# Stacked high and low parts for the gate's second product and the last state update

**Trace summary.** The page is one execution under the profiler, slowest core; times in us unless marked ns, Lnnn a source line. Parts: engine busy times, 40 slices in busy tenths (PEclk is TensorE's granted clock), DMA queues, the critical chain, the costliest instruction groups (busy, mean ns, idle before and its releaser), DMA issues.

```text
span 1907.6 us, 35423 instructions
## 1 busy us (share of the span) xinstructions
PE 1886.9 (99%) x15111; PEld 1843.2 (97%) x15111; DVE 1039.8 (55%) x1204; ACT 803.8 (42%) x1083; POOL 371.2 (19%) x461
## 2 busy tenths in 40 slices
PE   8999999999999999999999999999999999999997
PEld 8999999998999999999999999999999999999997
DVE  6656455564555644565466875444444454444555
ACT  5643445434454345543354553333333333333331
POOL 3430203202032120321116421001100010001400
PEclk9999999999999999999999999999999999999998
DMA  6654765447654576545654555555555555555542
GB/s 190 209 152 147 244 211 157 146 152 245 209 159 151 157 242 209 157 144 180 219 178 160 173 171 167 169 166 165 169 166 166 166 166 166 166 166 166 167 162 88
DMA packets 176725, 331.11 MB, mean 174 GB/s; under 512 B 11172, under 2 KB 30096, under 8 KB 176440
## 3 DMA queue, kind: packets, MB, share of 16 engines
q1 hardware_dynamic: 160680, 290.56, 49.1%
q10 hardware_dynamic: 10400, 19.81, 3.0%
q0 software_dynamic: 5488, 18.48, 2.9%
HBM read 307.38 MB, written 21.38 MB: 172 GB/s over the span
## 4 chain that ended last, share of the span: by engine, by line
PE 96%; DVE 2%; DMA 1%; ACT 0%; issue 0%; POOL 0%; POOLq 0%; ACTq 0%; DVEq 0%
PE bank L410 29%; PE bank L412 29%; PE bank L411 29%; PE gbank L673 2%; PE gbank L470 1%; PE gbank L686 1%; PE bank L436 1%; DVE w_lo L390 0%; DMA S<-in_state_gla 0%; DMA x_small<-in_meta 0%; PE gbank L657 0%; DMA out<-S 0%; PE gbank L825 0%; PE bank L442 0%; PE gbank L550 0%
## 5 line engine op out<-in xcount | busy, mean ns | idle before, releaser
L390 DVE TENSOR_TENSOR w_lo<-raw,w_hi 128x1024 fp32r<-128x1024 f32 x544 | 711.5, 1310 | 805.6 <-ACT w_hi L385 804.7
L385 ACT ACTIVATE w_hi<-raw 128x1024 fp32r<-128x1024 f32 x544 | 574.1, 1058 | 912.7 <-PE bank L412 910.3
L410 PE MATMUL bank<-x_hi,w_hi 128*128 128x288 f32 (+2 forms) x3008 | 896.2, 298 | 0.7 <-DVE w_lo L390 0.7
L411 PE MATMUL bank<-x_lo,w_hi 128*128 128x288 f32 (+2 forms) x3008 | 892.1, 297 | 0.0
L412 PE MATMUL bank<-x_hi,w_lo 128*128 128x288 f32 (+2 forms) x3008 | 890.0, 296 | 0.4 <-issue 0.4
L410 PEld LDWEIGHTS bank<-x_hi,w_hi 128*128 128x128 f32 x3008 | 566.4, 188 | 10.8 <-issue 8.2
L411 PEld LDWEIGHTS bank<-x_lo,w_hi 128*128 128x128 f32 x3008 | 566.3, 188 | 3.2 <-issue 1.9
L412 PEld LDWEIGHTS bank<-x_hi,w_lo 128*128 128x128 f32 x3008 | 565.6, 188 | 0.6 <-issue 0.6
L410 PE MATMUL bank<-f_hi,w_hi 128*128 128x288 f32 x1280 | 379.1, 296 | 0.6 <-issue 0.6
L412 PE MATMUL bank<-f_hi,w_lo 128*128 128x288 f32 x1280 | 379.6, 297 | 0.0
L411 PE MATMUL bank<-f_lo,w_hi 128*128 128x288 f32 x1280 | 373.5, 292 | 0.0
(11 more groups left out here) (324 smaller groups left out, 1076.3 us busy)
## 6 DMA issues: line engine op xcount, KB each, us to landing
raw<-in_w SPq DMA_DIRECT2D x256, 512.0 KB, 3.6
raw<-in_w_in SPq DMA_DIRECT2D x224, 512.0 KB, 3.6
out<-S ACTq DMA_DIRECT2D x36, 512.0 KB, 4.8
raw<-in_w_in SPq DMA_DIRECT2D x64, 256.0 KB, 3.0
S<-in_state_gla POOLq DMA_DIRECT2D x32, 512.0 KB, 6.6
raw<-in_w_o SPq DMA_DIRECT2D x32, 512.0 KB, 3.5
xrow<-in_x_prompt SPq DMA_DIRECT2D x4, 512.0 KB, 8.4
out<-yrow SPq DMA_DIRECT2D x8, 256.0 KB, 3.3
```

Of the source, the lines that this page charges most:

```text
L385: nc.scalar.activation(w_hi[:, s, :, :], raw[:, s, :, :], ACT.Copy).then_inc(hi_ready, 1)
L390: nc.vector.tensor_tensor(w_lo[:, s, :, :], raw[:, s, :, :], w_hi[:, s, :, :].bitcast(F32), ALU.subtract).then_inc(lo_ready, 1)
L410: nc.tensor.matmul(out, wh, a_hi[:, kt, c0:c1], start=(kt == 0), stop=False)
L411: nc.tensor.matmul(out, wh, a_lo[:, kt, c0:c1], start=False, stop=False)
```

**Timings so far.**

| what | value |
|---|---|
| median of three runs | 1908.92 us |
| profiled execution: its own time, its span | 1909.61 us, 1907.6 us |
| busy: TensorE, VectorE, ScalarE, GpSimd | 99%, 55%, 42%, 19% |
| chain that ended last, TensorE's share | 96% |
| mean granted TensorE clock | 0.995 |
| line 768, 16 records; line 747, 16 records | 3.1 us busy; 4.5 us busy |
| longest waits of TensorE: start-up (line 554); low part (line 410) | 4.6 us; 0.7 us |
| GpSimd on 128x1152: cast (line 2120), subtraction (line 2122) | 1146 ns, 3557 ns |

**Computes.**

```python
proj = u @ w_in
cb, cc, cx, q, k, v, g, a1, ga, gb = jnp.split(proj, idx, axis=-1)      # a1 has 16 columns
gk = jax.nn.log_sigmoid((a1 @ w_a2 + b_a2).astype(jnp.float32)) / GATE_NORM
...
s_new = jnp.exp(b_last[:, :, 0, :])[..., None] * s + jnp.einsum('nhsd,nhsv->nhdv', k * jnp.exp(b_last - b), v)
```

**Patch.** A value is split into a high part in float32r and a low part, the rest. In an 80-row tile rows 0 to 15, 32 to 47 and 64 to 79 hold high, high and low parts of one operand (weights, values) and high, low and high parts of the other, so that one float32r product over 80 rows sums high by high, high by low and low by high; the rows between are cleared. The gate's first result is split by VectorE, the gate weights by GpSimd, the keys by VectorE, the values by ScalarE and VectorE.

```diff
@@ -91,6 +91,8 @@
 READ_AFTER = [SLOTS - 1, SLOTS, SLOTS + 2]
 UPDATE_AFTER = [SLOTS + 3, UNITS, UNITS + 2]
 O2_W = DEC + META
+STACK = 2 * BLOCK + RANK
+STACKED = [slice(r, r + RANK) for r in (0, BLOCK, 2 * BLOCK)]
 
 
 def build(nc, x_prompt, x_sample, state_conv, state_gla, meta, ln_in_w, ln_in_b, w_in, conv_w,
...
@@ -131,8 +132,9 @@
         block_mask = sb("block_mask", [P, 4, BLOCK], BF16)
         segmask = sb("segmask", [P, NSEQ])
         carry = sb("carry", [P, T], BF16)
-        a1T = sb("a1T", [BAND + RANK, T])
-        wa2h = sb("wa2h", [BAND + RANK, P])
+        a1T = sb("a1T", [STACK, T], F32R)
+        wa2_rows = sb("wa2_rows", [STACK, DK])
+        wa2s = sb("wa2s", [STACK, DK], F32R)
         stT = sb("stT", [P, KT, NSEQ * 2])
 
         q_dec = sb("q_dec", [P, DT, O2_W])
...
@@ -163,7 +165,7 @@
                 lev=sb("lev", [P, 4, DT, T]), eb=sb("eb", [P, DT, T]), kh=sb("kh", [P, DT, T]),
                 bT=sb("bT", [P, DT, T]), qh=sb("qh", [P, DT, CHUNK]), prod=sb("prod", [P, 4, CHUNK]),
                 ktok=sb("ktok", [P, 2, DT, P]), kst=sb("kst", [P, DT, 96], F32R), vst=sb("vst", [P, NB, 96], F32R),
-                V=sb("V", [P, NB, T]), F=sb("F", [P, NB, N]), kt2=sb("kt2", [BAND + META, P]),
+                V=sb("V", [P, NB, T]), F=sb("F", [P, NB, N]), k2=sb("k2", [STACK, DT, P], F32R), v2=sb("v2", [STACK, DV], F32R),
                 kstk=sb("kstk", [96, DT, P]), kms=sb("kms", [96, 2, DT, P], F32R), tmpA=sb("tmpA", [P, CHUNK]),
                 onT=sb("onT", [P, NB, N]), QK=sb("QK", [P, NB, T]), A=sb("A", [P, NB, T]), B=sb("B", [P, NB, T]),
                 vtok=sb("vtok", [P, 3, DV]), vstk=sb("vstk", [96, DV], F32R), att=sb("att", [P, 3, CHUNK]),
...
@@ -742,9 +752,9 @@
                             last_chunk(h)
                         if unit == 6:
                             for d in range(DT):
-                                band = slice(BAND * d, BAND * d + META)
+                                pe.wait_ge(last_ready, h + 1)
                                 pe.wait_ge(g_free[1 + d], g_available(h, 1 + d, "s2"))
-                                nc.tensor.matmul(gbank[1 + d][:, :], kt2[band, :], vtok[band, 2, :],
+                                nc.tensor.matmul(gbank[1 + d][:, :], k2[:, d, :], v2[:, :],
                                                  start=True, stop=True).then_inc(g_full[1 + d], 1)
                 return after
 
@@ -760,12 +770,11 @@
                         dense_group(pe, HG * h + j, x_hi, x_lo, GROUP_COLS[j], after=sequences(h, j))
                     if j == 0:
 
-                        pe.wait_ge(wa2h_landed, 16 * DT * (h + 1))
-                        pe.wait_ge(g_free[3], 1)
+                        pe.wait_ge(wa2_ready, h + 1)
+                        pe.wait_ge(a1_ready, 1)
                         for d in range(DT):
                             pe.wait_ge(g_free[d], g_available(h, d, f"z{d}"))
-                            band = slice(BAND * d, BAND * d + RANK)
-                            nc.tensor.matmul(gbank[d][:, 0:T], wa2h[band, :], a1T[band, :],
+                            nc.tensor.matmul(gbank[d][:, 0:T], wa2s[:, d * P:(d + 1) * P], a1T[:, :],
                                              start=True, stop=True).then_inc(g_full[d], 1)
                     if j == 2:
                         pe.wait_ge(lev_ready, 7 * h + 3)
@@ -1129,7 +1138,9 @@
                         for c, w in enumerate([CHUNK, CHUNK, 48]):
                             act.wait_ge(g_full[c], g_filled(h, c, f"v{c}"))
                             if c == 2:
-                                nc.scalar.activation(vtok[BAND:BAND + META, c, :], gbank[c][0:META, :], ACT.Copy)
+                                act.wait_ge(stacks_clear, 1)
+                                nc.scalar.activation(v2[STACKED[0], :], gbank[c][0:META, :], ACT.Copy)
+                                nc.scalar.activation(v2[STACKED[1], :], gbank[c][0:META, :], ACT.Copy).then_inc(v2_hi_ready, 1)
                             nc.scalar.activation(vtok[0:w, c, :], gbank[c][0:w, :], ACT.Copy).then_inc(g_free[c], 1)
                         act.wait_ge(g_full[3], g_filled(h, 3, "vst"))
                         nc.scalar.activation(vstk[:, :], gbank[3][0:96, :], ACT.Copy).then_inc(g_free[3], 1)
@@ -1290,6 +1301,7 @@
                 nc.vector.memset(carry[:, c:c + 1], 0.0)
             nc.vector.memset(carry[:, PROMPT:T:DSEQ], 0.0)
             nc.vector.memset(wa1_parts[:, :, :].bitcast(F32), 0.0)
+            nc.vector.memset(a1T[:, :].bitcast(F32), 0.0)
             nc.vector.memset(q_seq[:, :, :, :], 0.0)
             nc.vector.memset(q_dec[:, :, :], 0.0).then_inc(const_ready, 1)
 
@@ -1333,8 +1345,13 @@
                     nc.vector.tensor_tensor(wa1_parts[:, :, WA_LO:WA_W], wa1[:, :, 0:RANK],
                                             wa1_parts[:, :, 0:RANK].bitcast(F32), ALU.subtract).then_inc(wa1_split, 1)
             dve.wait_ge(a1_low_ready, 1)
-            nc.vector.tensor_tensor(a1T[BAND:BAND + RANK, :], gbank[3][0:RANK, 0:T], a1_low[:, :], ALU.add)
-            nc.vector.tensor_tensor(a1T[0:RANK, :], gbank[3][0:RANK, 0:T], a1_low[:, :], ALU.add).then_inc(g_free[3], 1)
+            nc.vector.tensor_tensor(a1_full[:, :], gbank[3][0:RANK, 0:T], a1_low[:, :], ALU.add).then_inc(g_free[3], 1)
+            dve.wait_ge(g_free[3], 1)
+            nc.vector.tensor_copy(a1T[STACKED[2], :], a1_full[:, :])
+            nc.vector.tensor_copy(a1T[STACKED[0], :], a1_full[:, :]).then_inc(a1_step, 1)
+            dve.wait_ge(a1_step, 1)
+            nc.vector.tensor_tensor(a1T[STACKED[1], :], a1_full[:, :], a1T[STACKED[0], :].bitcast(F32), ALU.subtract)\
+                .then_inc(a1_ready, 1)
             dve.wait_ge(g_free[3], 1)
 
             def halves(ap, lo, hi, L):
@@ -1540,10 +1557,16 @@
                             last = nc.vector.tensor_tensor(att[0:48, 2, at:at + e - a], att[0:48, 2, a:e],
                                                            tmpA[0:48, a:e], ALU.add)
                         last.then_inc(att_ready, 1)
-                        for d in range(DT):
-                            last = nc.vector.tensor_copy(kt2[BAND * d:BAND * d + META, :],
-                                                         gbank[2][0:META, P + d * P:P + (d + 1) * P])
-                        last.then_inc(g_free[2], 1)
+                        dve.wait_ge(stacks_clear, 1)
+                        keys = gbank[2][0:META, P:P + DK].rearrange("p (d c) -> p d c", c=P)
+                        nc.vector.tensor_copy(k2[STACKED[2], :, :], keys)
+                        nc.vector.tensor_copy(k2[STACKED[0], :, :], keys).then_inc(k2_hi_ready, 1)
+                        dve.wait_ge(k2_hi_ready, h + 1)
+                        nc.vector.tensor_tensor(k2[STACKED[1], :, :], keys, k2[STACKED[0], :, :].bitcast(F32), ALU.subtract)\
+                            .then_inc(g_free[2], 1)
+                        dve.wait_ge(v2_hi_ready, h + 1)
+                        nc.vector.tensor_tensor(v2[STACKED[2], :], vtok[0:META, 2, :], v2[STACKED[0], :].bitcast(F32),
+                                                ALU.subtract).then_inc(last_ready, 1)
                     if j in (5, 6):
                         prompt_state(h, j - 5)
                     if j == 7:
@@ -1876,8 +1899,26 @@
                 .then_inc(sm_scale, 1)
             row_scales(1)
 
-            for d in range(DT):
-                pool.dma_start(wa2h[BAND * d:BAND * d + RANK, :], w_a2[0, :, d * P:(d + 1) * P]).then_inc(wa2h_landed, 16)
+            def load_gate(h):
+
+                for rows in STACKED:
+                    pool.dma_start(wa2_rows[rows, :], w_a2[0, :, h * DK:(h + 1) * DK]).then_inc(wa2h_landed, 16)
+
+            def split_gate(h):
+
+                pool.wait_ge(wa2h_landed, 16 * len(STACKED) * (h + 1))
+                if h > 0:
+                    pool.wait_ge(rs_ready, 3 * h)
+                alone(pool)
+                for rows in STACKED:
+                    last = nc.gpsimd.tensor_copy(wa2s[rows, :], wa2_rows[rows, :])
+                last.then_inc(wa2_high, 1)
+                pool.wait_ge(wa2_high, h + 1)
+                nc.gpsimd.tensor_tensor(wa2s[STACKED[2], :], wa2_rows[STACKED[2], :], wa2s[STACKED[2], :].bitcast(F32),
+                                        ALU.subtract).then_inc(wa2_ready, 1)
+
+            load_gate(0)
+            seq(nc.gpsimd.memset(wa2s[:, :].bitcast(F32), 0.0))
             seq(nc.gpsimd.memset(mask[:, :, :], 0.0))
             nc.gpsimd.affine_select(out=mask[:, 0, :], in_=mask[:, 0, :], compare_op=ALU.not_equal, fill=1.0, base=0,
                                     pattern=[[-1, P]], channel_multiplier=1)
@@ -1925,6 +1966,10 @@
             pool.wait_ge(const_ready, 1)
             pool.wait_ge(g_free[3], 1)
 
+            seq(nc.gpsimd.memset(k2[:, :, :].bitcast(F32), 0.0))
+            nc.gpsimd.memset(v2[:, :].bitcast(F32), 0.0).then_inc(stacks_clear, 1)
+            pool.wait_ge(stacks_clear, 1)
+
```

(24 more changed lines are left out.)

**Predicted.** The prediction took TensorE, busy for 99% of the span, to bound the kernel: 1908.9 - 5 (shed) + 8 (hole) + 2 (low clock) - 0.7 (swallowed wait) = about 1913.2 us, range 1909.3 to 1916.0.

**Effect.** The kernel needs nearly the same time, 0.32% more.

The changed kernel takes 1915.45 us (median of six runs, 1914.86 to 1916.21) against 1909.03 us of the kernel before in the same comparison: ratio 1.0032, 95% interval 1.0023 to 1.0042, or 6.42 us more.

The account below looks back on a forecast made before the run.

Parts of the forecast that it names:

- TensorE bounds the kernel, so what it sheds comes back in full: TensorE's queue, four heads: stacked gate and state-update products shed 4.2 to 5.8 us, taken as 5.
- The splitting of the first head's weights makes a hole of 8 us: First head's gate: GpSimd has the weights split at about 63.6 us, TensorE wants them at 55.8 us.
- The hole halves the clock, about 2 us: TensorE after the first head's hole: granted clock 0.50 for some microseconds, costing about 2 us.
- A wait of 0.7 us, which TensorE had later in the kernel before, may be swallowed by the hole: TensorE after the hole: later waits of 0.7 us may vanish, counted as 0.7 us less.
- Later heads pay nothing: Gate weights of later heads: GpSimd is done splitting long before TensorE needs them, so no hole there.
- The strongest way to the other side: First head: clock holds and GpSimd's steps are shorter, hole of 6 us against 5.8 shed, about 1909 us.

**Why the prediction was right, and where it was short.**

The change made the kernel slower by 6.42 us (1915.45 against 1909.03), and the main cause is one wait: for the first head, TensorE stands idle for 9.4 us until GpSimd has split the gate weights, which it does only behind its mask work, two clears and three loads of running states, and then runs at half clock, 2.1 us more. Shown by moving that one splitting into GpSimd's idle time at the start: 1904.41 us against 1909.49 of the kernel before, with no hole and the clock at 1.00. The balance closes: 5.1 us shed, 9.4 and 2.1 lost, sum 6.4. The forecast was 1913.2 us, with a range up to 1916.0.

- *TensorE bounds the kernel, so what it sheds comes back in full.* Right, except behind the last update. With the hole removed the stacked products brought 5.08 us net; the prediction took 5, within 4.2 to 5.8. With the state update alone stacked, 2.44 us came back, so the gate's share is 2.64. A pair of 512 columns cost 0.47 us, exactly the estimate, and 0.77 us less than the float32 pair with the delays at its edges. That the sum is so close is in part luck: a later head gave 1.39 us, more than the 1.25 taken; the last update gave nothing, because TensorE waits behind it for VectorE (below); and two short waits of the kernel before, 0.4 and 0.2 us, fell away.
- *The splitting of the first head's weights makes a hole of 8 us.* Right in mechanism, 1.4 us too small: TensorE stood 9.4 us. The clears, the loads and the splitting took about what was scaled from other rows (the splitting 2.1 us where about 2 was taken, though its parts were off: the copies took 1.26 us, where their share of the 1152-column cast would be 0.76); what was missed is that the mask work before them would itself end later, at 59.68 us and not at 58.17. Its last step of three small selections took 3.34 us and not 1.53, while the step before it was 0.45 us shorter. With the gate left as before, the step took 1.53 us again; with the gate stacked and its weights split early, 3.34 us. It goes with what the change adds on VectorE for the gate: two copies and a subtraction, which moved VectorE's next run of low-part subtractions from 54.16 to 55.00 us and closed a pause of 0.61 us in it. The prediction took that work as free because VectorE has slack.
- *The hole halves the clock, about 2 us.* Right: 2.1 us from the spacing of the products, and 2.06 us came back when the hole was filled with products whose result is not used. The trace of the kernel before held the sign of it, a granted clock of 0.50 after the start-up's wait of 4.6 us. The Trainium skill (TensorE: Matmul & The Clock Gate, section "What's actually happening") gives two states of the clock, 1.2 GHz when idle and 2.4 GHz when busy. The 0.50 behind the hole and the 1.00 after it agree with that.
- *A wait of 0.7 us, which TensorE had later in the kernel before, may be swallowed by the hole.* Wrong: TensorE's waits for low parts in the dense products are 1.1 us in the changed kernel, 0.7 before. And it went the other way round: a wait that the prediction did not count, 0.6 us before the first product of the output projection, grew to 1.4 us in the changed kernel, with the splitting moved, with the gate put back and with the hole filled, and took up the last update's saving (from that update to that product it was 5.47 us before and 5.56 us after).
- *Later heads pay nothing.* Right: in the second head the weights were split 18.6 us before they were wanted.

The forecast of 1913.2 us was 2.2 us short: 1.4 from the hole; 0.6 from what TensorE got back, 5.08 us where 5 and the swallowed 0.7 had been taken; 0.1 each from the low clock and from the kernel before (1909.03 here, 1908.9 there). The strongest way to the other side, a clock that holds and a shorter hole, did not come.

**What to carry to other kernels.**

When an operand's preparation moves onto another engine, look at the place in that engine's queue where it stands, not only at its slack: GpSimd was busy for 21% of the span and still late once, for the single use that came first. Put the preparation where the engine waits for something else, here 11.5 us for moving one call. And price a long idle stretch of TensorE twice, for itself and for the slower clock on the other side of it: here 9.4 and 2.1 us. Ask also where the saving can arrive: behind the last update TensorE waited for another engine, and 0.77 us of its own time saved nothing.

**What the runs showed of the hardware that was not expected.**

A small GpSimd instruction beside VectorE took six times as long (1.09 us against 0.18). Two answers for the three selections of 32x8 elements (count: duration ns min/median/max, first and last start), before and after:

```profile
L1920 POOL TENSOR_SCALAR_AFFINE_SELECT segmask<-segmask x3: 183/186/1063, 56.6 to 58.0; 32x8 f32<-32x8 f32 x3
```

```profile
L1961 POOL TENSOR_SCALAR_AFFINE_SELECT segmask<-segmask x3: 1065/1087/1089, 56.3 to 58.6; 32x8 f32<-32x8 f32 x3
```

and VectorE's timeline in these stretches, before and after:

```profile
54.16 3.50 DVE L390 TENSOR_TENSOR w_lo<-raw,w_hi 128x1024 fp32r<-128x1024 f32 x3
58.27 1.23 DVE L390 TENSOR_TENSOR w_lo<-raw,w_hi 128x1024 fp32r<-128x1024 f32 x1 [0.61 <-ACT w_hi L385]
```

```profile
55.00 4.63 DVE L400 TENSOR_TENSOR w_lo<-raw,w_hi 128x1024 fp32r<-128x1024 f32 x4
```

Before, VectorE pauses from 57.66 to 58.27 us, and two of the three selections fit there in 0.18 us each; after, it subtracts without a pause from 55.00 to 59.63 us, and each selection takes about as long as one subtraction (4.63 / 4 = 1.16 us). The three casts of the gate weights show the same: 1.26 us in the first head, while VectorE stands still, 4.12 us in the second and 3.4 us in the third and fourth, beside VectorE's work. The Trainium skill (SBUF — State Buffer, section "Who interferes with whom") says that a VectorE instruction with two inputs in SBUF (the on-chip memory) contends with a GpSimd instruction that reads SBUF. These rows agree: the subtraction reads two operands there, and only beside it did a selection take over 1 us. That this is the cause of the later end of the mask work, and so of the 1.4 us, is read from the times of five traces and was not tried by a run of its own.
